# Hybrid attention and DeltaNet block: the first norm inside the sparse projections' loop, and blocks of z between the convolution's blocks

### What is the reference?

```
def rmsnorm(x, g):
    return x * rsqrt(mean(x * x, axis=-1) + 1e-6) * g

h = rmsnorm(x, norm1_g)
proj = h @ w_in
nsa_q, nsa_kv, nsa_gate, gdn_qkv, gdn_z, gdn_b, gdn_a = split(proj)
q     = partial_rope(nsa_q, positions)             # 8 heads of 64; k of the 3 branches too
qkv   = silu(causal_depthwise_conv(gdn_qkv, w))    # 4 taps, 1536 channels
q, k  = l2norm(q), l2norm(k)                       # DeltaNet: 4 heads of 128
out   = rmsnorm(delta_rule(q, k, v, g, beta)) * silu(gdn_z)   # z: 512 channels
```

### What was edited?

- norm and proj are one stage with no barrier between them. `pe_norm` and `act_norm` now do one tile, and `dve_norm` is cut into the angles, `dve_normed` (one scaled tile) and `dve_transposed` (one tile into `hT`). The loop of proj calls them one and two tiles ahead.
- The norm's buffers can no longer lie under KV, so they move behind `gwb`, where gproj's buffers are; there is room for three x tiles instead of four. The transposes of the normed tile use one bank, ps5, and the third matmul group one bank, ps4.
- SP issues `esel` and the constants ahead of the fourth x tile, and POOL starts `pool_proj` straight behind its loads. The decay rate (`act_decay_rate`, `dve_decay_rate`, sequence 0) moves behind the loop.
- In gproj a table `GSEQ` gives PE's order: behind every third convolution block one of z; the z Silu of ACT stands at the same place. `GCG` gives the order of the `gwb` loads. DVE makes the sums for `rk` at block 40.

```diff
-    n_xt = [al(f"xt{i}", [128, D], F32) for i in range(4)]
+    n_xt = [al(f"n_xt{i}", [128, D], F32) for i in range(3)]
...
     def sp_load_x(e, s, i):
-        if i >= 4:
-            n_act.wait_ge(e, ("sq", s, i - 4))
-            n_dve.wait_ge(e, ("hn", s, i - 4))
+        if i >= 3:
+            n_act.wait_ge(e, ("sq", s, i - 3))
+            n_dve.wait_ge(e, ("hn", s, i - 3))
...
         for i in range(1 if s == 0 else 0, NT):
+            if i == 3:
+                for g in range(2):
+                    e.dma_start(out=QK[64:96, 8 + g, :], in_=esel_d[:]).then_inc(*esel_in.up(s, 16))
+                if s == 0:
+                    sp_consts(e)
             sp_load_x(e, s, i)
-            if s == 0 and i == 3:
-                sp_consts(e)
-        for g in range(2):
-            e.dma_start(out=QK[64:96, 8 + g, :], in_=esel_d[:]).then_inc(*esel_in.up(s, 16))
...
+    def pe_norm(e, s, i):
+        n_dve.wait_ge(e, ("hn", s, i))
+        if i:
+            n_dve.wait_ge(e, ("hT", s, i - 1))
+        for k in range(8):
+            t = e.transpose(psb[5][:, k * 128:(k + 1) * 128], n_hn[i % 2][:, k * 128:(k + 1) * 128], ident)
+        t.then_inc(*n_pe.up(("tp", s, i)))
...
+    for n_ in range(48):
+        GSEQ.append((n_ // 4, n_ % 4))
+        if n_ % 3 == 2:
+            GSEQ.append((12 + n_ // 12, n_ // 3 % 4))
+    GCG = [cg for g_ in range(4) for cg in (3 * g_, 12 + g_, 3 * g_ + 1, 3 * g_ + 2)]
...
     def pe_proj(e, s):
-        wqk_in.wait_ge(e, s)
-        wtm_in.wait_ge(e, s)
+        pe_norm(e, s, 0)
         esel_in.wait_ge(e, s)
         for i in range(NT):
             tsl = slice(i * 128, (i + 1) * 128)
+            if i + 1 < NT:
+                pe_norm(e, s, i + 1)
+            n_dve.wait_ge(e, ("hT", s, i))
+            wqk_in.wait_ge(e, s)
...
-            if i >= 2:
-                p_dve.wait_ge(e, ("graw", s, i - 2))
+            wtm_in.wait_ge(e, s)
+            if i:
+                p_dve.wait_ge(e, ("graw", s, i - 1))
             for kc in range(8):
-                m_ = mm(e, ps[4 + i % 2][:, 0:NTM], hT[:, kc, tsl], wtm[:, kc, :], kc == 0, kc == 7)
+                m_ = mm(e, ps[4][:, 0:NTM], hT[:, kc, tsl], wtm[:, kc, :], kc == 0, kc == 7)
...
     def act_proj(e, s):
+        act_norm(e, s, 0)
+        act_norm(e, s, 1)
         for i in range(NT):
             b = i % 2
+            if i + 2 < NT:
+                act_norm(e, s, i + 2)
...
     def dve_proj(e, s):
+        dve_normed(e, s, 0)
+        dve_normed(e, s, 1)
+        dve_transposed(e, s, 0)
         for i in range(NT):
             b = i % 2
+            if i + 1 < NT:
+                dve_transposed(e, s, i + 1)
+            if i + 2 < NT:
+                dve_normed(e, s, i + 2)
...
     def pe_gproj(e, s):
+        for p, (cg, tb) in enumerate(GSEQ):
+            n = 4 * cg + tb
+            w = GCG.index(cg)
+            gwb_in[w % 4].wait_ge(e, (s, w))
+            if p >= 5:
+                g_act.wait_ge(e, ("x", s) + GSEQ[p - 5])
...
     def act_gproj(e, s):
+            if n % 3 == 2:
+                z = (12 + n // 12, n // 3 % 4)
+                g_pe.wait_ge(e, ("p", s) + z)
+                act(e, zT[...], ps[GSEQ.index(z) % 5][:], AF.Silu).then_inc(*g_act.up(("x", s) + z))
...
     def dve_gproj(e, s):
+            if n == 40:
+                g_pe.wait_ge(e, ("sumsq", s, 31))
+                ss = ps[5][:, 0:128].rearrange("p (i c) -> p i c", c=8)
+                ts(e, rk2[:], ss[:, :, 4:8], EPS, None, ALU.add).then_inc(*g_dve.up(("kss", s)))
+                ts(e, epsq[:], ss[:, :, 0:4], EPS, EPS * 128 * 128, ALU.add, ALU.mult).then_inc(*g_dve.up("epsq"))
...
     def pe_program(e):
-            pe_norm(e, s)
-            const_in.wait_ge(e, "all")
-            barrier(e, "pe", ("norm", s))
             pe_proj(e, s)
```

More of the change, by code:

```diff
@@ L282, in build_program @@
     assert al.at <= B0
-    al = Arena(KV0)
-    n_xt = [al(f"xt{i}", [128, D], F32) for i in range(4)]
+    al = Arena(B0, "g")
+    gwb = [al(f"wb{i}", [128, 1024], BF16) for i in range(4)]
+    XB0 = al.at
+    xbuf = [al(f"xbuf{i}", [128, 515], F32) for i in range(2)]
+    AC0 = al.at
+    acc = [al(f"acc{i}", [128, 512], F32) for i in range(2)]
+    vtmp = [al(f"vtmp{i}", [128, 512], BF16) for i in range(2)]
+    sqb = [al(f"sqb{i}", [128, 512], BF16) for i in range(2)]
+    n_xt = [al(f"n_xt{i}", [128, D], F32) for i in range(3)]
+    al = Arena(XB0, "n")
     n_junk = al("junk", [128, D], BF16)
-    n_hn = [al(f"hn{i}", [128, D], BF16) for i in range(2)]
     n_stat = al("stat", [128, NT, 2], F32)
@@ L289, in build_program @@
     posf = al("posf", [128, NT], F32)
+    assert al.at <= AC0
+    al = Arena(AC0, "n")
+    n_hn = [al(f"hn{i}", [128, D], BF16) for i in range(2)]
     angi = al("angi", [128, 2, NT, 16], I32)
     ang = al("ang", [128, 2, NT, 16], F32)
[L294 to L299, removed]
     al = Arena(B0)
@@ L370, in build_program @@
     first_in, const_in, esel_in, pos_in, wqk_in, wtm_in, cw_in, wo_in = sig("first_in"), sig("const_in"), sig("esel_in"), sig("pos_in"), sig("wqk_in"), sig("wtm_in"), sig("cw_in"), sig("wo_in")
-    xt_in = [sig(f"xt_in{i}") for i in range(4)]
+    xt_in = [sig(f"xt_in{i}") for i in range(3)]
     gwb_in = [sig(f"gwb_in{i}") for i in range(4)]
@@ L504, in act_norm @@
[L504 to L523, removed]
+    def dve_normed(e, s, i):
+        n_act.wait_ge(e, ("rstd", s, i))
+        if i >= 2:
+            n_pe.wait_ge(e, ("tp", s, i - 2))
+        xt_in[i % 3].wait_ge(e, (s, i))
+        ts(e, n_hn[i % 2][:], n_xt[i % 3][:], n_stat[:, i, 1:2], None, ALU.mult).then_inc(*n_dve.up(("hn", s, i)))
@@ L616, in pe_proj @@
         p_dve.wait_ge(e, ("gind", s))
+        const_in.wait_ge(e, "all")
         mm(e, ps[0][:, 0:64], ltriT, g_all[:].rearrange("p a b -> p (a b)"), True, True)
@@ L766, in sums @@
             m_.then_inc(*g_pe.up(("sumsq", s, n)))
[L768 to L780, removed]
+        for p, (cg, tb) in enumerate(GSEQ):
[4 more added lines that the diff above has]
+                g_act.wait_ge(e, ("x", s) + GSEQ[p - 5])
+            for kc in range(8):
+                m_ = mm(e, ps[p % 5][:], gwb[w % 4][:, kc * 128:(kc + 1) * 128], hT[:, kc, tb * 512:(tb + 1) * 512], kc == 0, kc == 7)
+            m_.then_inc(*g_pe.up(("p", s, cg, tb)))
+            if 3 <= n < 35:
+                sums(n - 3)
+            if 34 <= n < 48:
+                vtok_transposes(n - 2)
+        vtok_transposes(46)
+        vtok_transposes(47)
     def act_gproj(e, s):
@@ L784, in copy_x @@
             b = n % 2
-            g_pe.wait_ge(e, ("p", s, n))
+            bank = ps[GSEQ.index((n // 4, n % 4)) % 5]
+            g_pe.wait_ge(e, ("p", s, n // 4, n % 4))
             if n >= 2:
@@ L789, in copy_x @@
                 g_pool.wait_ge(e, ("halo", s, n - 1))
-            act(e, xbuf[b][:, 3:515], ps[n % 5][:], AF.Copy).then_inc(*g_act.up(("copy", s, n)))
+            act(e, xbuf[b][:, 3:515], bank[:], AF.Copy).then_inc(*g_act.up(("copy", s, n)))
             if n >= 2:
                 g_act.wait_ge(e, ("silu", s, n - 2))
-            act(e, acc[b][:], ps[n % 5][:], AF.Copy, scale=convw[:, n // 4, 3:4]).then_inc(*g_act.up(("x", s, n)))
+            act(e, acc[b][:], bank[:], AF.Copy, scale=convw[:, n // 4, 3:4]).then_inc(*g_act.up(("x", s, n // 4, n % 4)))
         copy_x(0)
-        for n in range(64):
+        for n in range(48):
             cg, tb, b = n // 4, n % 4, n % 2
[L798 to L801, removed]
             if n + 1 < 48:
@@ L1661, in sp_program @@
             sp_norm(e, s)
-            for stage in ("norm", "proj", "gproj", "mix"):
+            for stage in ("proj", "gproj", "mix"):
                 barrier(e, "sp", (stage, s))
```

68 lines of the change are left out of this document (34 added, 34 removed).

### What did one profiled run look like?

The page is one execution under the profiler, slowest core; times in us unless marked ns, Lnnn a source line. Parts: engine busy times, 40 slices in busy tenths (PEclk is TensorE's granted clock), DMA queues, the critical chain, the costliest instruction groups (busy, mean ns, idle before and its releaser), DMA issues.

```text
span 2833.4 us, 53104 instructions; the slowest of 8 cores (2818.8 to 2833.4 us)
## 1 busy us (share of the span) xinstructions
PE 2314.1 (82%) x17716; PEld 1308.7 (46%) x17716; DVE 1438.0 (51%) x2825; ACT 1325.6 (47%) x2751; POOL 627.4 (22%) x879
## 2 busy tenths in 40 slices
PE   1887867777786999999929877676887779999997
PEld 1543345555563444444415333555665544444443
DVE  3558577777764422211254584777777553222122
ACT  3558546777783211111245683566787722112111
POOL 0201124443441121011002011343344411210100
PEclk9989978989997999999959898898999989999999
DMA  8001100000005775353280020000000076743522
GB/s 199 19 8 24 16 5 6 6 6 6 6 10 144 184 114 93 117 77 53 97 199 1 12 27 8 5 5 6 6 6 9 6 214 136 115 99 103 78 53 90
DMA packets 65689, 167.53 MB, mean 59 GB/s; under 512 B 8976, under 2 KB 9104, under 8 KB 64656
## 3 DMA queue, kind: packets, MB, share of 16 engines
q0 software_dynamic: 40176, 77.85, 18.4%
q1 hardware_dynamic: 25248, 86.27, 9.2%
HBM read 208.37 MB, written 33.55 MB: 85 GB/s over the span
## 4 chain that ended last, share of the span: by engine, by line
PE 61%; DVE 15%; issue 9%; ACT 6%; DMA 5%; POOL 3%; DVEq 1%; ACTq 0%; SPq 0%; POOLq 0%
PE ps L395 59%; DMA s_xt<-x 3%; DVE s_gacc L409 2%; DMA s_oxt<-x 2%; DVE s_gM L401 1%; DVE s_sm L401 1%; ACT s_PT L398 1%; DVE s_gSbf L401 1%; DVE s_Sst L401 1%; DVEq L59 1%; ACT s_gq L398 1%; ACT s_gxbuf L398 1%; ACT s_gacc L398 1%; ACT s_junk L398 1%; DVE s_impsum L401 1%
## 5 line engine op out<-in xcount | busy, mean ns | idle before, releaser
L398 ACT ACTIVATE s_PT<-ps 128x512 bf16<-128x512 f32 (+3 forms) x1152 | 519.3, 503 | 217.8 <-PE ps L395 211.3
L395 PE MATMUL ps<-s_hT,s_fwgu 128*128 128x512 bf16 x2816 | 613.0, 381 | 4.3 <-DVE s_hT L401 4.3
L395 PEld LDWEIGHTS ps<-s_hT,s_fwgu 128*128 128x128 bf16 x2816 | 276.5, 98 | 339.9 <-issue 10.9
L395 PE MATMUL ps<-s_QK 96*128 96x512 bf16 (+3 forms) x1088 | 365.9, 348 | 27.4 <-ACT s_PT L398 25.6
L401 DVE TENSOR_TENSOR s_factT<-ps,s_fsgt 128x512 bf16<-128x512 f32 x176 | 121.7, 692 | 487.3 <-PE ps L395 486.2
L398 ACT ACTIVATE s_fsgt<-ps 128x512 bf16<-128x512 f32 x176 | 105.2, 597 | 485.6 <-PE ps L395 485.5
L395 PE MATMUL ps<-s_fwd,s_factT 128*128 128x512 bf16 x1408 | 304.5, 379 | 0.0
L395 PE MATMUL ps<-s_Vtok,s_PT 128*128 128x65 bf16 x3296 | 285.3, 198 | 22.1 <-DVE s_onsa L401 14.0
L395 PEld LDWEIGHTS ps<-s_Vtok,s_PT 128*128 128x128 bf16 x3296 | 220.0, 101 | 125.0 <-issue 52.8
L395 PE MATMUL ps<-s_hT,s_gwb 128*128 128x512 bf16 x1024 | 242.4, 385 | 5.9 <-DVE s_nbeta L405 5.9
L409 DVE SCALAR_TENSOR_TENSOR s_gacc<-s_gxbuf,s_convw,s_gacc 128x512 f32<-128x512 f32 x288 | 213.2, 750 | 45.1 <-ACT s_gacc L398 24.7
(11 more groups left out here) (219 smaller groups left out, 3734.0 us busy)
## 6 DMA issues: line engine op xcount, KB each, us to landing
s_fwgu<-wg POOLq DMA_DIRECT2D x88, 256.0 KB, 4.2
s_fwgu<-wu POOLq DMA_DIRECT2D x88, 256.0 KB, 5.2
s_xt<-x SPq DMA_DIRECT2D x32, 512.0 KB, 7.7
s_oxt<-x SPq DMA_DIRECT2D x32, 512.0 KB, 10.4
x2s<-s_ox2t SPq DMA_DIRECT2D x32, 512.0 KB, 7.7
s_fx2t<-x2s SPq DMA_DIRECT2D x32, 512.0 KB, 4.1
out<-s_fx3t SPq DMA_DIRECT2D x32, 512.0 KB, 2.9
s_fwd<-wd POOLq DMA_DIRECT2D x44, 256.0 KB, 6.3
```

The lines of the kernel that those rows point to most:

```text
L395: return e.matmul(out, lhsT, rhs, start=start, stop=stop, skip_group_check=skip)
L398: return e.activation(out=out, in_=in_, func=func, **kw)
```

### What were the times without the change?

| | us |
|---|---|
| three runs | 2835.41, 2835.78, 2838.67 |
| median | 2835.78 |
| the profiled execution | 2834.88 |
| its span, slowest core (core 1) | 2833.4 |
| spans of the 8 cores | 2818.8 to 2833.4 |
| mean granted TensorE clock, all cores | 0.926 to 0.929 |

### What was expected?

Stages, separated by barriers, add up, each with its own limit: loads, PE, then ACT and DVE, then PE alone. Gains 31.3 + 35.8 − 7 + 41.4 = 101.5 give 2733.4 us profiled, median 2734; range 2717 to 2763.

### What happened to the run time?

New time over old: 0.9637, so faster.

The changed kernel takes **2735.57 us** (2732.21, 2735.57 and 2736.84; two more executions, in which the cores of one die showed a mean clock of 0.87 to 0.88, are left out), against 2835.78 before. The ratio is 0.9637, with an interval of 0.9624 to 0.9650. The forecast was 2734.

What follows compares the result with a forecast made beforehand.

Steps and rivals of the forecast that it cites:

- Pitch of a tile: Merged norm and projections: PE bounds each tile at 5.32 us, 4.88 today plus 0.44 for eight more transposes.
- A pitch of 5.9 us or more: Merged loop, rival: hand-offs between ACT, DVE and PE set 5.9 to 6.5 us a tile; 2751 to 2768 us, chance 0.16.
- Sequence 0: Merged stage of sequence 0: fourth x tile at 52.2 us, last token transposes at 131.7 against 163.47, 31.8 us gained.
- The "nothing" for the hold in sequence 0: Start of sequence 0: POOL's memsets delay DVE, but tiles 0 and 1 still finish before the fourth x tile; costs nothing.
- Sequence 1: Merged stage of sequence 1: 35.8 us gained without a memset hold, less 7 for one memset.
- the 7 us: Start of sequence 1: one POOL memset holds DVE's first normalised tile, taken as −7; both memsets would give 10.
- The memsets hold nobody: Start of sequence 1, rival: DVE writes the first tile at 1434.9 despite POOL's memsets; 2727 us, chance 0.20.
- Convolution stage: Moving z between convolution blocks saves 24.2 us at the end, costs 3.5: 20.7 a sequence, 41.4 in all.
- five blocks are hidden: Last third of the convolution stage: ACT is busy 27.5 of 43 us, so five z blocks cost nothing.
- The 2.7 us named as the price without cover: Last third of the convolution stage: what the five z blocks would cost if ACT's idle time didn't hide them.
- x in sequence 1: Merged stage of sequence 1, rival: late x tiles starve it; 10 us more, 2744 us, chance 0.08.
- Clock: Merged loop, rival: it stays at 1.2 GHz, a tile costs 10.6 us and the kernel takes 2891 us; chance 0.02.

Runs made afterwards that it cites:

- both experiments: Against the change, POOL's QK memsets wait for the sequence's last normalised tile: 2724.54 us, ratio 0.9596; or are cut into ten of 2048 elements: ratio 0.9605.

### Why the prediction came out

The time was 1.6 us off (2735.6 against 2734), and part of that is luck: the stages came to 97.1 us against 101.5 forecast, with errors of both signs, and 2.3 us came from stages that weren't in the sum.

- **Pitch of a tile:** as forecast, 5.32 against 5.33 measured, bound by PE with no wait. A pitch of 5.9 us or more didn't show.
- **Sequence 0:** 32.3 against 31.8. The slowest core started its fourth x tile at 50.65 (forecast 52.2) and its transposes at 53.55 (55.09); from there to the last token transposes it took 77.7 us, where 76.6 were counted, since the first matmuls after the idle time were slower (6.01 us in their row, forecast 5.08). The "nothing" for the hold in sequence 0 is right for the cores that wait for x. On five others the hold is what sets the start; it costs nothing only as long as the constants make x late.
- **Sequence 1:** 26.6 against 28.8. Here a step was wrong: the forecast let DVE have its second tile between the memsets, so that Q of tile 0 would start 26.6 us after the issue of wqk. Both memsets hold a tile, and it starts at 29.6 (1400.38 less 1370.76), 3 us later; the rest of the stage was 0.5 us shorter than counted. That the price of the hold on the slowest core still comes near the 7 us is chance: without the hold the weights are 2 us later there than forecast, so the merge alone gains 34.0 and not 35.8, and the hold takes 7.4 of it. On the cores whose weights land early it takes 11 to 13.
- **The memsets hold nobody:** wrong, and shown so by both experiments. The Trainium skill (SBUF — State Buffer, "Who interferes with whom") says that this mode of `tensor_scalar` and GpSimd share ports, held for a whole instruction by the one that came first. The trace agrees, with 11.15 us for an instruction of 0.753, and with 2.25 once the memset is in pieces. By the rule the second memset, issued at 31.74 and so ahead of the second tile, should have been expected to hold that one, too.
- **Convolution stage:** 18.6 and 19.7 against 20.7 each. The 3.5 us for the first two thirds measured 3.1. The step that failed is "five blocks are hidden" in the last third: they cost some 3 us a sequence. ACT's busy time, 27.5 of 43 us, was taken for cover. But what the z block used up was PE's lead, and behind it stands a wait of PE for ACT, which the forecast had counted into PE's time and not as a dependence. The 2.7 us named as the price without cover was near it. One of the signs named also failed: ACT was to be busy above 0.9 in the first two thirds, and is at 81.9 of 95.3 us, 0.86.
- **x in sequence 1:** PE's steps show no wait for it in the change. **Clock:** 0.98 through the merged loop, at the level of 2.4 GHz.
- **Other stages:** 2.3 us between the two slowest cores weren't in the sum. The cores of the change differ by up to 20 us (2714 to 2734): up to 7 at the end of the merged stage of sequence 0, 12 from there to the issue of wqk in sequence 1, and 7 behind sequence 1's merged stage. Which core is last was not followed further.

### What carries over to other kernels?

When two stages are merged, look at what the barrier between them had kept apart. Here it kept POOL's clearing of a buffer off DVE's first tiles: 7 to 13 us in sequence 1 by core, and 9 in sequence 0 once x was early as well, for two instructions that can as well run later or in pieces. Idle time on an engine doesn't hide new work if another engine's lead is what the new work eats; follow the ring (who waits for whom, and how many blocks ahead), not the shares. And where two waits end at nearly the same time, take both away before judging either: in sequence 0 here, alone each looked nearly worthless.

### What did the runs show of the hardware?

- A POOL memset and DVE's tensor_scalar from fp32 to bf16 exclude each other for whole instructions. The loss is inside the duration of the one that came second (11.15 us for 0.753, and 4.05 for 3.50 the other way round), and no row shows a wait. Look for a maximum far above the median in a group's durations.
- Whoever comes next gets its turn between two POOL instructions: ten memsets of 1.9 us did the work of 13.74 and 3.50 us with no tile held longer than 2.25.
